# A key block, a gate block, eight convolution taps and a norm moved between places and engines

## The chip, the cores and the metric

The kernel runs on one core of a Trainium2 chip. The metric is the device time of one execution in microseconds (us), as the median of several runs.

## The reference

A sequence of 256 tokens of width 1024 goes through two blocks in float32. The first has a gated feed-forward, a latent attention (8 heads) beside a differential attention (4 heads), a second feed-forward and an embedding gate. The second has a recurrence beside a convolution, a cross attention to a memory, a pooling mixer, a second layer of the cross attention, and feed-forwards, each with a layer norm behind it. The parts that matter here, with shapes and types left out:

```python
# recurrence and convolution of the second block
h = x @ w_in
q, f_pre, i_v, g, a, a_gate = split(h)
o = hgrn2_chunked(q, k, i_v, log_f)       # chunks of 32 tokens, state carried along
o = rms(o) * hg_norm_g * silu(g)
u = conv(a * sigmoid(a_gate), cv_w) + cv_b   # 31 taps, causal, per channel
u = silu(layer_norm(u))
y = concat(o, u) @ w_out

# cross attention to the memory, twice
q, k, v = x @ w_q, mem_n @ w_k, mem_n @ w_v
p = softmax(q @ k.T * scale)
x = layer_norm(x + (p @ v) @ w_o)
```

## The kernel before

All weights come as a stream of blocks of 128x1024 float32 (512 KB), in the order of the table LAYOUT, by DMAs that SyncE issues into a ring of seven raw buffers. A product in fp32 is made of three products in fp32r (`three`, L1997 to L1999): high half by high half, low half of the weight by high half of the operand, high half by low half. For this ScalarE rounds each block to its high half (`part_hi`, L637) and VectorE takes the rest (`part_lo`, L1182), five blocks ahead of use, each time that a slot of the ring of halves comes free: `blk()` in the program of an engine is that step. Blocks in the list WHOLE aren't split; TensorE multiplies them in full fp32 (`whole_chunk` L2019, and L2664 for a gate block), which takes four fp32 products of 512 columns for a gate block, two records each in the trace, instead of twelve fp32r products.

The programs of the five engines are written out by hand: each engine works its queue in the written order, and semaphores tie the queues together. There is no scheduler. The places that the change touches:

- **The memory's keys and values.** For the first cross attention (l = 0) sixteen blocks, eight of values and then eight of keys, are multiplied with the normed memory inside the first block of the model, as filling for TensorE (`mem_blocks` of PE, ACT and DVE). Two come ahead of the query projection (qup); the others stand between the transpositions of the latent attention's keys (`turn_heads`, L2506, two times eight) and queries (sixteen), then inside the attention itself, one behind the scores of each of some heads (KV_FILL; KV_FREE is the number ahead of the attention). Four value blocks make a group that is added up in one pair of PSUM banks; ScalarE copies the pair out with two operations (L830) behind the fourth, a key block with one (L826). Both value groups of l = 0 use the banks 6 and 7.
- **The attention's head of the queue.** For each head TensorE makes the scores (`scores`, L2345), VectorE adds the bias and takes the maxima (`softmax_in`, L1548, four operations and a scalar step L1551), ScalarE the exponentials. The second head's scores wait for VectorE's four reads of the first (s_biased).
- **The recurrence.** Behind the twenty blocks of ab_in come the recurrence's scores (L2646), transpositions (L2652), the first gate block (L2664) and then for each of four heads the chunk products (L2680), VectorE's state update (L1893, L1896) and the outputs (L2693). The next gate blocks stand between the heads.
- **The convolution.** VectorE makes all 31 taps for four channel groups, 124 operations (`conv_taps`, L1835 and L1838), in pieces set by the tables `ahead` and `behind_lo` between its other work.
- **The end of a memory attention** (`memory_attention`, twice). The layer norm goes by halves of 128 tokens. VectorE makes the statistics (L1500, L1508, L1510), GpSimd the root (L581), VectorE a factor (L1516) and the second half of the columns (L1517), ScalarE the first half of the columns (`ln_norm`, L791), TensorE transposes (`ln_turn`, L2077), ScalarE applies gain and offset (L799) and rounds to the high part (L804), VectorE takes the low part (`ln_lo`, L1200). The parts of a half are of 1, 1, 2, 2 and 2 chunks.

Of the kernel before, what the change touches and what calls it, by code (L numbers as in the profile page):

```python
# [17 lines left out]
S = 256  # L18
# [39 lines left out]
def ffn_place(kind, n, i=0):  # L58
# [5 lines left out]
    if n < 5:  # L64
# [13 lines left out]
LAYOUT = [("ffn1", FFN_BLOCKS), ("w_in", 12), ("kvup", 1), ("w_dv", 4), ("mem0a", 2), ("qup", 2), ("mem0c", 14),  # L78
          ("w_out", 8), ("ffn2", 4), ("ple_proj", 2), ("ffn2b", FFN_BLOCKS - 4), ("mem1a", 2), ("ple_gate", 8), ("ab_in", 20), ("ab_g", 4), ("mem1b", 4), ("ab_out", 8), ("mem1c", 2), ("xa_q0", 8), ("xa_o0", 8),
# [8 lines left out]
WHOLE = [FIRST["ab_in"] + n for n in (0, 1, *range(10, 16), 20)]  # L88
# [96 lines left out]
def build(nc, x_d, first_d, mem_d, pT, prm_d, id_d, cst_d, late_d, row_d, w_d, out):  # L185
    with ExitStack() as ctx:
# [160 lines left out]
        hg, at = region(at, 2, HALF)  # L347
        ho_rc, ho_ss = rstd[:, 0:2 * HG_HEADS], rstd[:, 2 * HG_HEADS:4 * HG_HEADS]
# [58 lines left out]
        row_in, y_set = sems("row_in y_set")  # L407

# [41 lines left out]
        KV_FREE = 16 - len(KV_FILL)  # L450
# [37 lines left out]
        def k_bank(l, k):  # L488
            return PB[(4 if l == 1 and k < 2 else 6) + (k + (l == 0 and k >= 6)) % 2]

        def k_evacs(l, k):

            if l == 0:
                return 4 + (0 if k < 2 else k if k == 6 else k - 2 if k == 7 else k - 1)
            return 12 + max(k - 1, 0)
# [131 lines left out]
        def _(act):  # L627
# [244 lines left out]
            def memory_attention(l):  # L872
# [22 lines left out]
                ln_x(v, 0, 0, DC)  # L895
                blk()
                ln_norm(v, 1)
# [76 lines left out]
            mem_blocks(0, 0, 2)  # L974
# [12 lines left out]
            for j in range(4):  # L987
                if j % 2 == 0:
                    mem_blocks(0, 2 + j // 2, 3 + j // 2)
# [48 lines left out]

            ends = flat(bsum).rearrange("p (g s) -> p g s", s=HG_CHUNK)[:, :, HG_CHUNK - 1:HG_CHUNK]
            for n in range(20):  # L1040
# [7 lines left out]
                blk()  # L1048
                if 8 <= n < 12:
# [9 lines left out]
                    nc.scalar.activation(hk[:, h, :], hk[:, h, :], ACT.Copy, scale=upper[:, h:h + 1]).then_inc(k_ready, 1)  # L1059
                if 12 <= n < 16:  # L1060
                    done(b)
                    nc.scalar.activation(hq[:, n - 12, :], half(4 + n % 4, 0), ACT.Copy).then_inc(q_evac, 1)
                if n == 19:
                    done(b)
                    for t in range(2):
                        nc.scalar.activation(hv[:, t, :], PB[4 + t][:, :], ACT.Copy).then_inc(v_copy, 1)
                if n == 14:
# [4 lines left out]
                                         ).then_inc(e_ready, 1)  # L1072
            act.wait_ge(sc_ps, 1)
# [3 lines left out]

            for h in range(HG_HEADS):
                if h == HG_HEADS - 2:
                    done(FIRST["ab_g"] + 3)  # L1080
# [7 lines left out]
                for t in range(2):  # L1088
                    w, k = slice(h * P, (h + 1) * P), 2 * h + t
                    nc.scalar.activation(ho_sq_buf[:, t, w], PB[4 + t][:, w], ACT.Square, accum_out=ho_ss[:, k:k + 1]).then_inc(ho_sq, 1)  # L1090
                if 0 < h < HG_HEADS - 1:
# [69 lines left out]
        def _(dve):  # L1161
# [428 lines left out]
            def memory_attention(l):  # L1590
# [27 lines left out]
                ln_lo(v, 0, 0, 2)  # L1618
                ln_stats(v, 1)
                ln_lo(v, 0, 2, 4)  # L1620
# [88 lines left out]
            mem_blocks(0, 2)  # L1709
# [7 lines left out]
            mem_blocks(2, 3)  # L1717
# [6 lines left out]
            mem_blocks(3, 4)  # L1724
# [7 lines left out]
            mem_blocks(4, 5)  # L1732
# [8 lines left out]
            mem_blocks(5, KV_FREE)  # L1741
# [82 lines left out]
            last = [None]  # L1824

            def conv_taps(n):

                for _ in range(min(n, CC * CV_K - sum(taps))):
                    c = [c for c in range(CC) if taps[c] < CV_K and sum(taps) >= comes[c]]
# [9 lines left out]
                    if k < CV_K - 1:  # L1839
# [4 lines left out]
                    taps[c] += 1  # L1844

# [8 lines left out]
            ahead = (0, 0, 2, 1, 3, 0, 0, 0, 0, 0, 0, 27, 8, 0, 1, 11, 0, 0, 4, 4)  # L1854
# [1073 lines left out]
```

## Time and profile before

| what | us |
| --- | --- |
| median of 3 runs | 1244.57 (1243.76 to 1244.69) |
| the profiled execution | 1244.2 |
| its span | 1242.4 |
| TensorE busy | 1233.9 (99%) |
| VectorE busy | 804.0 (65%) |
| ScalarE busy | 655.1 (53%) |
| GpSimd busy | 30.7 (2%) |

The span is the profiled part of the execution. A TensorE record's end is modelled, so its products look as if they overlapped; starts are what to go by. A group of one kind that runs without a break is one row with a count.

### The profile page before, as it was taken

What the parts mean: (1) busy time and instruction counts of PE and PEld (TensorE: products, weight loads), DVE (VectorE), ACT (ScalarE), POOL (GpSimd) and SP (SyncE); (2) the same over time, 40 slices, a digit from 0 to 9 for tenths busy, and PEclk for the clock granted to TensorE, in tenths of its full rate; (3) what the DMA queues carried; (4) which work ended last, traced back from release to release, by engine and by line L of the source; (5) the groups of instructions that cost most, each with busy time, mean ns of one, the idle gap of its engine ahead of it and who ended that gap; (6) DMA issues with size and microseconds to landing.
All of it is one profiled execution on the core that took longest, in us unless ns stands there. A gap on an engine that the chain in (4) does not pass through costs nothing.

```text
span 1242.4 us, 16147 instructions
## 1 busy us (share of the span) xinstructions
PE 1233.9 (99%) x6320; PEld 1047.5 (84%) x6320; DVE 804.0 (65%) x1213; ACT 655.1 (53%) x991; POOL 30.7 (2%) x36
## 2 busy tenths in 40 slices
PE   9999999999999999999999999999999999999997
PEld 7888888888888888899978888888888888888886
DVE  5655556878757555578999765655557675755455
ACT  7555546668574444464536745544445754644442
POOL 0000000010000000000001000000001000000000
PEclk9999999999999999999999999999999999999999
DMA  9755556452355555544344634655555443565540
GB/s 368 275 184 176 191 181 199 157 197 84 113 175 185 187 189 189 186 163 175 114 170 159 215 119 170 204 186 186 189 187 167 170 153 121 198 223 188 187 168 34
DMA packets 60890, 219.95 MB, mean 177 GB/s; under 512 B 6672, under 2 KB 8208, under 8 KB 60176
## 3 DMA queue, kind: packets, MB, share of 16 engines
q1 hardware_dynamic: 60528, 218.55, 51.9%
q8 instruction: 50, 0.82, 0.3%
q10 hardware_dynamic: 288, 0.39, 0.1%
q14 instruction: 24, 0.20, 0.1%
HBM read 217.86 MB, written 1.05 MB: 176 GB/s over the span
## 4 chain that ended last, share of the span: by engine, by line
PE 99%; DVE 0%; DMA 0%; issue 0%; ACT 0%; DVEq 0%
PE bank L1997 27%; PE bank L1999 27%; PE bank L1998 27%; PE bank L2049 2%; PE bank L2019 2%; PE bank L2248 2%; PE bank L2050 1%; PE bank L2397 1%; PE bank L2358 1%; PE bank L2218 1%; PE bank L2369 1%; PE bank L2390 1%; PE bank L2352 1%; PE bank L2030 1%; PE bank L2140 0%; PE bank L2105 0%
## 5 line engine op out<-in xcount | busy, mean ns | idle before, releaser
L1182 DVE TENSOR_TENSOR w_lo<-w_raw,w_hi 128x1024 fp32r<-128x1024 f32 x385 | 471.2, 1228 | 346.8 <-ACT w_hi L637 345.5
L637 ACT ACTIVATE w_hi<-w_raw 128x1024 fp32r<-128x1024 f32 x385 | 406.3, 1059 | 429.5 <-PE bank L1999 407.0
L1997 PE MATMUL bank<-w_hi,x_hl 128*128 128x512 f32 (+2 forms) x908 | 356.4, 393 | 0.1
L1999 PE MATMUL bank<-w_hi,x_hl 128*128 128x512 f32 (+2 forms) x908 | 351.5, 387 | 0.0
L1998 PE MATMUL bank<-w_lo,x_hl 128*128 128x512 f32 (+2 forms) x908 | 351.2, 387 | 0.0
L1999 PEld LDWEIGHTS bank<-w_hi,x_hl 128*128 128x128 f32 x908 | 170.5, 188 | 34.6
L1997 PEld LDWEIGHTS bank<-w_hi,x_hl 128*128 128x128 f32 x908 | 170.6, 188 | 33.9 <-issue 0.5
L1998 PEld LDWEIGHTS bank<-w_lo,x_hl 128*128 128x128 f32 x908 | 170.7, 188 | 33.0
L1997 PE MATMUL bank<-w_hi,h_hi 128*128 128x512 f32 (+1 forms) x364 | 141.9, 390 | 0.0
L1999 PE MATMUL bank<-w_hi,h_lo 128*128 128x512 f32 (+1 forms) x364 | 141.3, 388 | 0.0
L1998 PE MATMUL bank<-w_lo,h_hi 128*128 128x512 f32 (+1 forms) x364 | 141.2, 388 | 0.0
L1999 PEld LDWEIGHTS bank<-w_hi,h_lo 128*128 128x128 f32 x364 | 68.3, 188 | 14.0
L1998 PEld LDWEIGHTS bank<-w_lo,h_hi 128*128 128x128 f32 x364 | 68.4, 188 | 13.7
L1997 PEld LDWEIGHTS bank<-w_hi,h_hi 128*128 128x128 f32 x364 | 68.3, 188 | 13.6
L1838 DVE SCALAR_TENSOR_TENSOR arena<-arena,prm 128x256 f32<-128x256 f32 x120 | 49.6, 478 | 0.1
L2049 PE MATMUL bank<-x_hl,w_hi 128*128 128x512 f32 x128 | 46.6, 407 | 0.0
L1997 PE MATMUL bank<-m_hi,w_hi 128*128 128x256 f32 x128 | 37.7, 295 | 0.0
L1997 PE MATMUL bank<-x_hl,w_hi 128*128 128x256 f32 x128 | 36.6, 286 | 0.0
L1999 PE MATMUL bank<-x_hl,w_lo 128*128 128x256 f32 x128 | 36.2, 283 | 0.0
L1998 PE MATMUL bank<-x_hl,w_hi 128*128 128x256 f32 x128 | 36.2, 283 | 0.0
L1998 PE MATMUL bank<-m_lo,w_hi 128*128 128x256 f32 x128 | 36.2, 283 | 0.0
L1999 PE MATMUL bank<-m_hi,w_lo 128*128 128x256 f32 x128 | 36.2, 283 | 0.0
(322 smaller groups left out, 1379.0 us busy)
## 6 DMA issues: line engine op xcount, KB each, us to landing
w_raw<-weights_d SPq DMA_DIRECT2D x394, 512.0 KB, 3.3
arena<-ln_rows_d SPq DMA_DIRECT2D x3, 1024.0 KB, 5.5
arena<-weights_d SPq DMA_DIRECT2D x4, 512.0 KB, 5.4
arena<-late_d SPq DMA_DIRECT2D x1, 1056.0 KB, 6.2
arena<-first_d SPq DMA_DIRECT2D x2, 512.0 KB, 5.7
xs<-x_d SPq DMA_DIRECT2D x2, 512.0 KB, 6.5
kv_mem<-mem_d SPq DMA_DIRECT2D x1, 1024.0 KB, 12.0
out_d<-kv_mem SPq DMA_DIRECT2D x3, 256.0 KB, 2.1
```

The costliest lines, as they stand in the source:

```text
L637: nc.scalar.activation(w_hi[:, slot(b), :], w_raw[:, b % RAW, :], ACT.Copy).then_inc(hi_ready, 1)
L1182: nc.vector.tensor_tensor(w_lo[:, slot(b), :], w_raw[:, b % RAW, :], w_hi[:, slot(b), :].bitcast(F32), ALU.subtract).then_inc(lo_ready, 1)
L1838: ins = nc.vector.scalar_tensor_tensor(conv[:, c, :], src, w, conv[:, c, :], ALU.mult, ALU.add)
L1997: nc.tensor.matmul(out, wh, xh, start=start, stop=False, skip_group_check=True)
L1998: nc.tensor.matmul(out, wh, xl, start=False, stop=False, skip_group_check=True)
L1999: return nc.tensor.matmul(out, wl, xh, start=False, stop=stop, skip_group_check=True)
L2019: ins = nc.tensor.matmul(out, w_raw[:, b % RAW, k * P:(k + 1) * P], x[:, k, 0, :], start=k == 0, stop=k == TILES - 1)
L2030: ins = nc.tensor.matmul(outs[w], w_raw[:, (b + w) % RAW, k * P:(k + 1) * P], x[:, k, 0, :], start=k == 0, stop=k == TILES - 1, skip_group ...
L2049: nc.tensor.matmul(bank[:, :], wh, flat(x_hl[:, k, :, :]), start=k == 0, stop=k == TILES - 1, skip_group_check=True)
L2050: return nc.tensor.matmul(bank[:, 0:S], wl, x_hl[:, k, 0, :], start=False, stop=k == TILES - 1, skip_group_check=True)
L2218: ins = nc.tensor.matmul(PB[t][:, :], xa[:, c, t * P:(t + 1) * P], wa[:, b, o], start=c == 0 and kind == "high", stop=c == 7 and kind == " ...
L2248: ins = nc.tensor.transpose(PB[2 + k][:, at:at + P], hf[:, t, (2 * k + j) * P:(2 * k + j + 1) * P], ident)
```

## The change

Four edits, and counts of semaphores that follow from them.

1. The last key block of l = 0 leaves its place behind the attention's transpositions and comes as a table entry of its own, mem0d, behind ab_in. On TensorE it stands behind the recurrence's value products, ahead of the recurrence's scores. KV_FREE goes from 9 to 8, and each `mem_blocks` call ahead of the attention begins and ends one block earlier. The fills inside the attention stay where they are and take the key blocks one number lower.
2. The first gate block leaves WHOLE: it is split and multiplied by twelve fp32r products.
3. ScalarE makes the last two of the 31 taps for each channel group (`make_taps`, products alone) into two buffers, and VectorE adds these with two operations over all four groups (`add_taps`, 128x1024). VectorE's remaining 116 taps are spread anew. VectorE's `blk()` at n = 15 moves to n = 16, one more comes behind the masked scores, and ScalarE's at n = 15 moves behind a copy.
4. At the end of both memory attentions ScalarE's norm of the second half comes ahead of the first `blk()`, and VectorE takes three low parts of the first half ahead of the second half's statistics instead of two, and one behind them instead of two.

```diff
-LAYOUT = [... ("w_dv", 4), ("mem0a", 2), ("qup", 2), ("mem0c", 14),
+LAYOUT = [... ("w_dv", 4), ("mem0a", 1), ("qup", 2), ("mem0c", 14),
-          ... ("ab_in", 20), ("ab_g", 4), ...
+          ... ("ab_in", 20), ("mem0d", 1), ("ab_g", 4), ...
-WHOLE = [FIRST["ab_in"] + n for n in (0, 1, *range(10, 16), 20)]
+WHOLE = [FIRST["ab_in"] + n for n in (0, 1, *range(10, 16))]
-        KV_FREE = 16 - len(KV_FILL)
+        KV_FREE = 15 - len(KV_FILL)
@@ ScalarE, memory_attention @@
                 ln_x(v, 0, 0, DC)
+                ln_norm(v, 1)
                 blk()
-                ln_norm(v, 1)
                 blk()
                 ln_x(v, 1, 0, DC)
@@ ScalarE, recurrence's blocks @@
+            def make_taps(pieces):
+                for j, c in pieces:
...
+                    nc.scalar.activation(tap_buf[j][:, c, :], ub[:, c, k:k + S], ACT.Copy, scale=col("cv_w", c * CV_K + k)
+                                         ).then_inc(tap_made, 1)
+            TAP_AT = {4: [(0, 0), (0, 1), (1, 0), (1, 1)], 5: [(0, 2), (1, 2)], 7: [(0, 3), (1, 3)]}
...
                 if n == 19:
...
+                    mem_blocks(0, 15, 16)
@@ VectorE, memory_attention @@
-                ln_lo(v, 0, 0, 2)
+                ln_lo(v, 0, 0, 3)
                 ln_stats(v, 1)
-                ln_lo(v, 0, 2, 4)
+                ln_lo(v, 0, 3, 4)
                 ln_norm(v, 1)
                 ln_lo(v, 0, 4, NX)
@@ VectorE, recurrence's blocks @@
+            def add_taps(lo, hi):
+                for j in range(lo, hi):
...
+                    nc.vector.tensor_tensor(flat(conv), flat(conv), flat(tap_buf[j]), ALU.add).then_inc(tap_added, 1)
-            ahead = (0, 0, 2, 1, 3, 0, 0, 0, 0, 0, 0, 27, 8, 0, 1, 11, 0, 0, 4, 4)
+            ahead = (0, 0, 2, 1, 3, 0, 0, 0, 3, 0, 0, 18, 8, 0, 1, 11, 0, 0, 5, 6)
+            add_ahead = {8: (0, 2)}
...
             masked_scores()
-            conv_taps(9)
+            blk()
+            conv_taps(4)
@@ TensorE @@
-            mem_blocks(0, 0, 2)
+            mem_blocks(0, 0, 1)
...
-            mem_blocks(0, 2, 3)
+            mem_blocks(0, 1, 2)
             turn_heads(kf, 4, 0, 4, k_t)
-            mem_blocks(0, 3, 4)
+            mem_blocks(0, 2, 3)
             turn_heads(kf, 4, 4, 8, k_t)
-            mem_blocks(0, 4, 8)
+            mem_blocks(0, 3, 7)
             turn_heads(qf, 0, 0, 8, q_t)
-            mem_blocks(0, 8, KV_FREE)
+            mem_blocks(0, 7, KV_FREE)
...
+            mem_blocks(0, 15, 16)
             pe.wait_ge(hk_ready, 2)
...
             pe.wait_ge(v_copy, 2)
+            pe.wait_ge(mem_evac, 14)
             output_gate(0)
```

The lines of the changed kernel stand some 5 to 50 higher: L1997 to L1999 are L2045 to L2047 there, L2506 is L2556, L1500 is L1528, L1200 is L1228, L1182 is L1210, L1516 and L1517 are L1544 and L1545.

TensorE at the border of the two value groups, from the fourth block's last three products on. Before (m_hi and m_lo are the halves of the normed memory; L2506 transposes keys of the latent attention):

```order
L1997 MATMUL bank<-w_hi,m_hi 128x512
L1998 MATMUL bank<-w_lo,m_hi 128x512
L1999 MATMUL bank<-w_hi,m_lo 128x512
L2506 MATMUL bank<-ident,kv_mem 96x128 [waits k_evac]
L2506 MATMUL bank<-ident,kv_mem 96x128 x7
L1997 MATMUL bank<-w_hi,m_hi 128x512 [waits lo_ready,mem_evac]
L1998 MATMUL bank<-w_lo,m_hi 128x512
```

After, in the same place:

```order
L2045 MATMUL bank<-w_hi,m_hi 128x512
L2046 MATMUL bank<-w_lo,m_hi 128x512
L2047 MATMUL bank<-w_hi,m_lo 128x512
L2045 MATMUL bank<-w_hi,m_hi 128x512 [waits lo_ready,mem_evac]
L2046 MATMUL bank<-w_lo,m_hi 128x512
```

The eight transpositions stand ahead of the fourth block now, and the product that waits for the copy (mem_evac) follows the fourth block directly.

TensorE from the last value block of the recurrence to the chunk products. Before (L2646 scores, L2652 transpositions, L2664 the gate block in full fp32, L2680 chunk products):

```order
L1997 MATMUL bank<-w_hi,x_hl 128x512
L1998 MATMUL bank<-w_lo,x_hl 128x512
L1999 MATMUL bank<-w_hi,x_hl 128x512
L2646 MATMUL bank<-arena 128x128 [waits hk_ready]
L2646 MATMUL bank<-arena 128x128 x7
L2652 MATMUL bank<-ident,arena 128x128 [waits hk_ready]
L2652 MATMUL bank<-ident,arena 128x128 x7
L2664 MATMUL bank<-w_raw,xs 128x512 [waits raw_in4,v_copy]
L2664 MATMUL bank<-w_raw,xs 128x512 x3
L2680 MATMUL bank<-arena 128x128 [waits sc_ready,kend_tr]
```

After, from the last products of the key block that has come in between (L2697 scores, L2703 transpositions, then the gate block's first products out of twelve):

```order
L2045 MATMUL bank<-m_hi,w_hi 128x256
L2046 MATMUL bank<-m_lo,w_hi 128x256
L2047 MATMUL bank<-m_hi,w_lo 128x256
L2697 MATMUL bank<-arena 128x128 [waits hk_ready]
L2697 MATMUL bank<-arena 128x128 x7
L2703 MATMUL bank<-ident,arena 128x128 [waits hk_ready]
L2703 MATMUL bank<-ident,arena 128x128 x7
L2045 MATMUL bank<-w_hi,x_hl 128x512 [waits lo_ready,mem_evac,v_copy]
L2046 MATMUL bank<-w_lo,x_hl 128x512
L2047 MATMUL bank<-w_hi,x_hl 128x512
```

The gate block's products are now fp32r, wait for the low halves of its weights and also for the key block's copy.

VectorE at the end of the first memory attention, from the first half's low parts on. Before (x_hl holds high and low parts, tokst the statistics):

```order
L1200 TENSOR_TENSOR x_hl<-xs,x_hl 128x128 [waits xh_ready] x2
L1500 BN_STATS tokst<-bank 128x6 [waits block_done]
L1508 BN_AGGR tokst<-tokst 128x2 [waits vec_chain]
L1510 TENSOR_SCALAR tokst<-tokst 128x1 [waits vec_chain]
L1200 TENSOR_TENSOR x_hl<-xs,x_hl 128x2x128 [waits xh_ready] x2
L1516 TENSOR_SCALAR tokst<-tokst 128x1 [waits rooted]
L1517 TENSOR_SCALAR xs<-bank,tokst 128x4x128
L1200 TENSOR_TENSOR x_hl<-xs,x_hl 128x2x128 [waits xh_ready]
L1182 TENSOR_TENSOR w_lo<-w_raw,w_hi 128x1024 [waits hi_ready] x2
L1200 TENSOR_TENSOR x_hl<-xs,x_hl 128x128 [waits xh_ready] x2
```

After:

```order
L1228 TENSOR_TENSOR x_hl<-xs,x_hl 128x128 [waits xh_ready] x2
L1228 TENSOR_TENSOR x_hl<-xs,x_hl 128x2x128 [waits xh_ready]
L1528 BN_STATS tokst<-bank 128x6 [waits block_done]
L1536 BN_AGGR tokst<-tokst 128x2 [waits vec_chain]
L1538 TENSOR_SCALAR tokst<-tokst 128x1 [waits vec_chain]
L1228 TENSOR_TENSOR x_hl<-xs,x_hl 128x2x128 [waits xh_ready]
L1544 TENSOR_SCALAR tokst<-tokst 128x1 [waits rooted]
L1545 TENSOR_SCALAR xs<-bank,tokst 128x4x128
L1228 TENSOR_TENSOR x_hl<-xs,x_hl 128x2x128 [waits xh_ready]
L1210 TENSOR_TENSOR w_lo<-w_raw,w_hi 128x1024 [waits hi_ready] x2
L1228 TENSOR_TENSOR x_hl<-xs,x_hl 128x128 [waits xh_ready] x2
```

The third low part has moved ahead of the second half's statistics; the rest keeps its order.

## Rows read from the trace of the kernel before

**Rows 1.** Page, chain that ended last: share of the span by engine

```profile
PE 99%; DVE 0%; DMA 0%; issue 0%; ACT 0%; DVEq 0%
```

**Rows 2.** TensorE's waits: line, engine waited for, us in total, times, longest

```profile
PE bank L1997 <- DVE x_hl L1200: 0.4, 2, 0.2
```

**Rows 3.** Timeline, TensorE, between value groups: start, us, engine, line, operation, tiles, count

```profile
257.63 0.39 PE L1999 MATMUL bank<-w_hi,m_lo 128*128 128x512 f32 x1
...
258.71 0.50 PE L1997 MATMUL bank<-w_hi,m_hi 128*128 128x512 f32 x1
259.04 0.40 PE L1998 MATMUL bank<-w_lo,m_hi 128*128 128x512 f32 x1
```

**Rows 4.** Timeline, ScalarE, same place (in brackets: idle before, releaser)

```profile
258.06 1.09 ACT L830 ACTIVATE kv_mem<-bank 128x512 f32<-128x512 f32 x2 [1.36 <-PE bank L1999]
```

**Rows 5.** Timeline, TensorE, ahead of the attention's scores

```profile
269.51 0.39 PE L1999 MATMUL bank<-w_hi,m_lo 128*128 128x512 f32 x1
...
274.24 0.28 PE L1999 MATMUL bank<-m_hi,w_lo 128*128 128x256 f32 x1
...
278.59 0.71 PE L2345 MATMUL bank<-arena 64*128 64x256 f32 x4
```

**Rows 6.** Timeline, VectorE, same place

```profile
272.00 1.23 DVE L1182 TENSOR_TENSOR w_lo<-w_raw,w_hi 128x1024 fp32r<-128x1024 f32 x1 [2.41 <-ACT w_hi L637]
275.92 1.23 DVE L1182 TENSOR_TENSOR w_lo<-w_raw,w_hi 128x1024 fp32r<-128x1024 f32 x1 [2.69 <-ACT w_hi L637]
```

**Rows 7.** Timeline, TensorE, gate block ahead of the recurrence

```profile
635.26 3.60 PE L2664 MATMUL bank<-w_raw,xs 128*128 128x512 f32 x8
638.79 0.72 PE L2680 MATMUL bank<-arena 32*128 32x128 f32 x14
```

**Rows 8.** Timeline, VectorE, scan among the convolution's taps

```profile
612.22 2.29 DVE L1864 TENSOR_TENSOR_SCAN arena<-kv_mem,arena 128x1024 f32<-128x1024 f32 x1 [0.48 <-ACT arena L1047]
```

**Rows 9.** Timeline, TensorE, end of the first memory attention

```profile
764.59 0.39 PE L1998 MATMUL bank<-h_lo,x_hl 128*128 128x512 f32 x1
764.82 0.39 PE L1999 MATMUL bank<-h_hi,x_hl 128*128 128x512 f32 x1
765.38 0.50 PE L1997 MATMUL bank<-h_hi,x_hl 128*128 128x512 f32 x1 [0.17 <-DVE x_hl L1200]
...
768.03 0.39 PE L1999 MATMUL bank<-w_hi,x_hl 128*128 128x512 f32 x1
768.36 1.09 PE L2077 MATMUL bank<-ident,xs 128*128 128x128 f32 x8
...
770.78 0.50 PE L1997 MATMUL bank<-h_hi,x_hl 128*128 128x512 f32 x1
```

**Rows 10.** Timeline, VectorE, same end

```profile
763.86 0.70 DVE L1500 BATCH_NORM_STATS2 tokst<-bank 128x6 f32<-128x512 f32 x1 [0.28 <-PE bank L1999]
...
764.91 0.41 DVE L1200 TENSOR_TENSOR x_hl<-xs,x_hl 128x256 fp32r<-128x256 f32 x1
...
765.92 0.21 DVE L1516 TENSOR_SCALAR tokst<-tokst 128x1 f32<-128x1 f32 x1
...
769.30 1.23 DVE L1182 TENSOR_TENSOR w_lo<-w_raw,w_hi 128x1024 fp32r<-128x1024 f32 x1 [0.40 <-ACT w_hi L637]
770.44 0.49 DVE L1200 TENSOR_TENSOR x_hl<-xs,x_hl 128x128 fp32r<-128x128 f32 x2
```

**Rows 11.** Timeline, ScalarE, same end

```profile
763.98 0.42 ACT L804 ACTIVATE x_hl<-xs 128x256 fp32r<-128x256 f32 x1
...
767.55 0.76 ACT L791 ACTIVATE xs<-bank,tokst 128x512 f32<-128x512 f32 x1
768.21 1.05 ACT L637 ACTIVATE w_hi<-w_raw 128x1024 fp32r<-128x1024 f32 x1
```

**Rows 12.** Timeline, GpSimd, roots of the first and the second half

```profile
759.61 0.54 POOL L581 TENSOR_TENSOR tokst<-tokst 128x1 f32<-128x1 f32 x1 [64.05 <-DVE tokst L1510]
765.07 0.65 POOL L581 TENSOR_TENSOR tokst<-tokst 128x1 f32<-128x1 f32 x1 [4.93 <-DVE tokst L1510]
```

More of the change, by code:

```diff
@@ L347, in build @@
         hg, at = region(at, 2, HALF)
+        TAP_MADE = 2
+        tap_bufs = [ag, flat(hg).rearrange("p (c s) -> p c s", s=S)]
+        tap_buf = [tap_bufs[i] for i in (0, 1)]
+        tap_last = [max([i for i in range(j) if tap_buf[i] is tap_buf[j]], default=-1) for j in range(TAP_MADE)]
         ho_rc, ho_ss = rstd[:, 0:2 * HG_HEADS], rstd[:, 2 * HG_HEADS:4 * HG_HEADS]
@@ L1823, in _ @@
             taps, made, comes = [0] * CC, [0] * CC, (0, 6, 12, 26)
-            last = [None]
+            last, added = [None], [0]
             def conv_taps(n):
-                for _ in range(min(n, CC * CV_K - sum(taps))):
-                    c = [c for c in range(CC) if taps[c] < CV_K and sum(taps) >= comes[c]]
+                if n:
+                    dve.wait_ge(tap_added, added[0])
+                for _ in range(min(n, CC * (CV_K - TAP_MADE) - sum(taps))):
+                    c = [c for c in range(CC) if taps[c] < CV_K - TAP_MADE and sum(taps) >= comes[c]]
                     c = min(c, key=lambda i: (i == last[0], taps[i]))
@@ L1844, in conv_taps @@
                     taps[c] += 1
+            def add_taps(lo, hi):
+                for j in range(lo, hi):
+                    dve.wait_ge(tap_made, max(7, CC * (j + 1)))
+                    dve.wait_ge(tap_added, added[0])
+                    for c in range(CC):
+                        dve.wait_ge(vec_chain, made[c])
+                    nc.vector.tensor_tensor(flat(conv), flat(conv), flat(tap_buf[j]), ALU.add).then_inc(tap_added, 1)
+                    added[0] = j + 1
             def masked_scores():
@@ L1880, in _ @@
                     blk()
-                if n != 1:
+                if n not in (1, 15):
                     blk()
+                if n == 16:
+                    blk()
+                add_taps(*add_behind.get(n, (0, 0)))
                 conv_taps(behind_lo[n])
             masked_scores()
-            conv_taps(9)
+            blk()
+            conv_taps(4)
             for h in range(HG_HEADS):
@@ L2317, in mem_blocks @@
                             pe.wait_ge(mem_evac, k_evacs(l, n))
+                        if l == 0 and n == 6:
+                            pe.wait_ge(s_max, 10)
                         if l == 0 and n == 7:
-                            pe.wait_ge(s_max, 10)
+                            pe.wait_ge(q_evac, HG_HEADS)
                         chunk(b, k_bank(l, n)[:, 0:S], m_hi, m_lo)
@@ L2581, in _ @@
                 else:
-                    pe.wait_ge(mem_evac, 12)
+                    pe.wait_ge(mem_evac, 11)
                     pe.wait_ge(do_rows, 1)
@@ L2621, in _ @@
                 if n in (2, 3):
-                    pe.wait_ge(mem_evac, 11 + n)
+                    pe.wait_ge(mem_evac, 10 + n)
                 if 4 <= n < 12 and n % 2 == 0:
@@ L2848, in weight_stream @@
            for l in range(2)]
-    parts["mem0a"], parts["mem0c"] = mem[0][:2], mem[0][2:]
+    parts["mem0a"], parts["mem0c"], parts["mem0d"] = mem[0][:1], mem[0][1:15], mem[0][15:]
     at = 0
```

51 lines of the change are left out of this document (34 added, 17 removed).

## The prediction

> **What bounds the kernel now.** I read the chain of waits first. TensorE is 99% of the chain that ended last [rows 1]: whatever the other engines do, the time is the length of TensorE's row of products plus the places where it has to stop. So I read next who it waits for. The list of its waits has three entries; the one that bears on this change is a product at L1997 held by VectorE's low halves (x_hl, L1200), twice, 0.4 us together [rows 2]. That list counts only time beyond the modelled end of the product before, so for every place that the change touches I measured from start to start instead: one 512-column fp32r product follows the other after 0.23 us (764.59 to 764.82 [rows 9]), and a larger step is a stop. An edit on VectorE or ScalarE therefore costs nothing unless it makes such a stop, and gains nothing unless it removes one. The sum is made against the profiled execution's 1244.2 us (span 1242.4), which is 0.4 below the median of 1244.57; I add the 0.4 at the end.
>
> **The moved key block.** Its 24 products of 256 columns are the same ahead of the attention and behind the recurrence's values, so on TensorE it is a zero, apart from switches of at most 0.1 between product forms. Its 512 KB load and its split into halves move with it, past the loads and splits of everything in between: in SP's queue, on ScalarE and on VectorE each block between comes one position earlier, five blocks ahead of use, which hurts nobody. What the move does cost is that every block before the attention slides forward by one against the transpositions, and that makes two stops.
>
> *First stop.* The last block of value group 0 is followed by the first of group 1, which writes the same two banks and must wait for ScalarE's copy of them. Before, eight transpositions stood between the two: last product 257.63, next group 258.71 [rows 3]. ScalarE began the first of its two copies at 258.06 and both took 1.09 [rows 4], so the first was over at some 258.66, just in time. After, the two blocks are neighbours. The next product could follow after 0.23, but comes after 1.03 to 1.08: a wait of 0.80 to 0.85. After a stop the first product takes 0.33 (258.71 to 259.04) instead of 0.23 [rows 3], 0.10 more, and some 0.05 of the old 1.08 may itself have been a wait, since the copy ended there, which goes. **+0.90** (0.80 to 0.95). Without the copy in the way it would be nothing.
>
> *Second stop.* The scores of the second head wait for VectorE to read the scores of the first (L1548, four reads). Those reads stand in VectorE's queue behind the split (L1182) of the block fetched for the slot just freed, and that split stands behind ScalarE's half of it, which stands behind the copies of the block just multiplied. Before, the block just multiplied was the key block: last product 274.24 and second scores 278.59, so 4.35 of other products lay between [rows 5]; VectorE began the split at 275.92 [rows 6], 1.68 after that last product, and TensorE went on 2.67 after that, without room to spare. After, the block just multiplied is the last value block. Its last product (269.51 [rows 5]) was followed by a split only at 272.00 [rows 6], 2.49 later, since ScalarE has two 512-column copies to make first. So the second scores can come 2.49 + 2.67 = 5.16 after the last product, and TensorE reaches them after 4.35: **+0.80** (0.7 to 0.9). All the work from there on has its old spacing, so I count it once.
>
> **The gate block split.** Before, the whole block runs from 635.26 to the recurrence's first products at 638.79, 3.53 [rows 7]. After, there are 12 fp32r products, of which the first behind transpositions takes 0.33 as above: 0.33 + 11 x 0.23 = 2.86. That is 0.67 less, with a switch of some 0.1 between forms at either end: **-0.70** (-0.60 to -0.75). The split adds one L637 and one L1182 some five blocks earlier, both in idle time of their engines. TensorE waits there now for the moved block's copy as well (mem_evac 14), queued on ScalarE behind the copies of hv; the transpositions and scores in between, about 1.4 us, hide it.
>
> **The taps.** VectorE loses eight steps on 128x256, for which the nearest row is L1200 of that size with 0.41 [rows 10], and gets two additions of the size of L1182, 1.23 each [rows 6]: -3.3 + 2.5. The additions stand ahead of the scan, where VectorE waited 0.48 for ScalarE's logarithm anyway [rows 8]; that wait hides a lateness of up to 0.48. On ScalarE the eight tap steps are no longer than that, and lie in its idle time between blocks. Behind the masked scores VectorE now has a split and four taps (1.2 + 1.6) instead of nine taps (3.7): 0.9 less, while TensorE's way to the same point gets 0.7 shorter. So the first head's state is not later than before. I take **0**, and 0.3 either way as the bound.
>
> **The ends of the memory attentions.** Before, TensorE stops at 764.82 to 765.38, 0.33 over its step, for a low half, and at 768.03 to 768.36, 0.10, for ScalarE's norm [rows 9]. The change brings both forward. But three low parts now stand ahead of the second half's statistics. The third needs ScalarE's high part, made from 763.98 for 0.42 [rows 11], so VectorE's L1200 (0.41) runs from 764.43, and the statistics, which began at 763.86 [rows 10], begin at 764.78 to 764.84: 0.92 later, since VectorE's operations overlap a little. GpSimd's root follows them: 765.07 for 0.65 [rows 12] becomes 765.99 to 766.53 or 766.64, by its two durations (0.54 and 0.65). L1516 (0.21 [rows 10]) ends at 766.75 to 766.87, and there ScalarE starts the norm. The norm was to gain by being ahead of a split; now two splits stand behind it in a row. Norm to split is 0.66 (767.55 to 768.21 [rows 11]) and a half split of 1.05, handing over 0.1 before its end as the norm of 0.76 does, takes 0.95, so the two halves begin at 767.5 and 768.4 and the second is done at 769.5. VectorE's two L1182 begin at 768.56 and, 1.14 after that (the step from L1182 to L1200 at 769.30 and 770.44 [rows 10]), at 769.70, and the low half that TensorE needs comes another 1.14 later, at 770.84 to 770.94 against 770.44. TensorE started the second half at 770.78 [rows 9]; it starts 0.40 to 0.50 later. What it gained at the two earlier stops is waited away here. **+0.43** for each end; both ends have the same instructions and the same wait (the entry with count 2 [rows 2]): +0.86 (0.78 to 1.00).
>
> A rule speaks on the root. The row shows 0.65 while VectorE's L1200 (764.91, 0.41 [rows 10]) ran over its start, and 0.54 with VectorE idle [rows 12]. The Trainium skill ("SBUF — State Buffer", section "SBUF: two separate sides") says that a VectorE operation with two SBUF inputs and a GpSimd operation that reads SBUF lock each other out for a whole instruction; by that the root would have ended no sooner than 765.32 + 0.54 = 765.86, and it ended at 765.72. By the rule each end would cost 0.14 more and the sum would be 0.3 higher; I go by the rows.
>
> **Sum:** 0.90 + 0.80 - 0.70 + 0.86 = +1.86, so 1246.1 by the profiled execution and **1246.4** by the median. The bounds of the terms (+1.53 to +2.25) with the 0.3 of the taps either way give 1245.8 to 1247.1.
>
> **Rivals.**
> *A: the ends do what they are arranged for.* If VectorE's statistics don't wait for the third part (ScalarE's high part earlier than in the rows), the stops of 0.33 and 0.10 go and nothing comes back: 2 x -0.43 instead of +0.86, sum +0.14, 1244.7. For it: ScalarE's norm is clearly late before. Against it: the 0.92 is read from rows of the very instructions that are exchanged.
> *B: the stops ahead of the attention are hidden.* This needs ScalarE's copies to begin sooner than 0.43 after the last product. Sum -0.70 + 0.86 = +0.16, 1244.7; with A too, -1.56, 1243.0, which is still within the bound of no change. Against it: the copies' place behind the last product is the same code.
> *C: slower.* The stop at the second scores comes again at the scores of the third and fourth head and the first of the next kind, because VectorE stays behind by one split. Each repeat costs 0.80: one gives +2.66, 1247.2, and three +4.3, 1248.8. It decides as soon as VectorE's lag isn't taken up by TensorE's own stop. For it: there was no room at the second scores before. Against it: the stop moves TensorE and leaves VectorE, so the next scores should find it in time.
> *D: the change doesn't do what it says at the gate.* The split block's halves come late, so the 0.70 is waited: +2.56, 1247.1.
>
> **How the numbers follow.** A difference under 0.2% (2.5 us) is about what a measurement of this kernel can't tell from none: no change is 1242.1 to 1247.1. My forecast has a chance of 0.64, A 0.09, B 0.08 (with both at once in it), C 0.14, D 0.05. Faster needs more than A and B together: 0.02. Slower is C, half of D and the upper tail of the forecast, 0.18. The same: 0.80. The range leaves out the upper part of C and the case of A and B together: 1244.6 to 1247.5.
>
> **What would show it.** First stop: ScalarE's copy ends just before the first product of value group 1, which comes about 1.1 after the product before it. Second stop: about 5.2 between the last product of the last value block and the second scores. Ends: second-half statistics 0.9 later, the root with them, two L637 in a row and two L1182 in a row, and a TensorE stop of about 1.1 before the second half's first product, with none at the two places before. Gate: 2.9 between the transpositions and the recurrence. Wrong would be a stop of TensorE at later heads' scores, in the recurrence, or at the convolution's transpositions.

## The result, and the profile after

The changed kernel takes 1246.93 us, the median of 15 runs (1246.19 to 1247.27), against 1244.32 us for the kernel before (15 runs, 1243.76 to 1244.77): a ratio of 1.002 (95% interval 1.0014 to 1.0027), 2.6 us slower. The profiled execution, the longest of the fifteen, took 1247.27 us with a span of 1245.3.

The page of the changed kernel, its row of busy times and its chain of waits by engine:

```profile
PE 1232.8 (99%) x6324; PEld 1047.8 (84%) x6324; DVE 804.1 (65%) x1208; ACT 658.9 (53%) x1000; POOL 31.1 (2%) x36
...
PE 95%; DMA 2%; DVE 1%; ACT 1%; SPq 0%; issue 0%; POOL 0%; DVEq 0%; ACTq 0%
```

TensorE is still busy for 99% and 1.1 us less than before, while the span is 2.9 us longer. Its share of the chain fell from 99% [rows 1] to 95%: it stops for others now. The list of its waits names them (line, engine waited for, us in total, times, longest):

```profile
PE bank L2045 <- DVE x_hl L1228: 2.0, 2, 1.0
...
PE bank L2045 <- ACT kv_mem L835: 0.7, 1, 0.7
PE bank L2045 <- DVE w_lo L1210: 0.7, 1, 0.7
PE bank L2395 <- DVE small L1576: 0.6, 1, 0.6
PE bank L2045 <- ACT arena L1109: 0.2, 1, 0.2
```

Before, the row for x_hl had 0.4 in two waits [rows 2]. It has 2.0 now: these are the two ends. The value copy (kv_mem) and the reads of the first head's scores (small) are the two new stops that the prediction named. The rows for ACT arena (0.2) and for w_lo (0.7) were not in it.

**First stop.** TensorE, timeline at the border of the value groups, then ScalarE:

```profile
259.23 0.39 PE L2047 MATMUL bank<-w_hi,m_lo 128*128 128x512 f32 x1
260.31 0.50 PE L2045 MATMUL bank<-w_hi,m_hi 128*128 128x512 f32 x1 [0.69 <-ACT kv_mem L835]
```

```profile
259.66 1.08 ACT L835 ACTIVATE kv_mem<-bank 128x512 f32<-128x512 f32 x2 [1.36 <-PE bank L2047]
```

From product to product it is 1.08 us. ScalarE begins its copies 0.43 after the last product, as in [rows 4].

**Second stop.** TensorE at the last value product and at the second scores, then VectorE's split in between:

```profile
272.87 0.39 PE L2047 MATMUL bank<-w_hi,m_lo 128*128 128x512 f32 x1
...
278.02 1.14 PE L2395 MATMUL bank<-arena 64*128 64x256 f32 x8 [0.63 <-DVE small L1576]
```

```profile
275.36 1.22 DVE L1210 TENSOR_TENSOR w_lo<-w_raw,w_hi 128x1024 fp32r<-128x1024 f32 x1 [4.18 <-ACT w_hi L642]
```

The split begins 2.49 and the second scores begin 5.15 after the last value product; by the rows of before it was to be 2.49 and 5.16.

**Gate.** TensorE, the gate block's first product and the chunk products:

```profile
637.47 0.48 PE L2045 MATMUL bank<-w_hi,x_hl 128*128 128x512 f32 x1
...
640.40 0.72 PE L2732 MATMUL bank<-arena 32*128 32x128 f32 x14
```

It is 2.93 from 637.47 to 640.40, where [rows 7] have 3.53.

**Ends.** The first one, TensorE, VectorE, ScalarE, GpSimd, to be held against [rows 9 to 12]:

```profile
766.71 0.40 PE L2047 MATMUL bank<-h_hi,x_hl 128*128 128x512 f32 x1
766.95 0.39 PE L2045 MATMUL bank<-h_hi,x_hl 128*128 128x512 f32 x1
...
769.50 0.39 PE L2047 MATMUL bank<-w_hi,x_hl 128*128 128x512 f32 x1
769.74 1.03 PE L2125 MATMUL bank<-ident,xs 128*128 128x128 f32 x8
...
771.77 0.40 PE L2047 MATMUL bank<-w_hi,x_hl 128*128 128x512 f32 x1
773.18 0.51 PE L2045 MATMUL bank<-h_hi,x_hl 128*128 128x512 f32 x1 [1.02 <-DVE x_hl L1228]
```

```profile
766.67 0.69 DVE L1528 BATCH_NORM_STATS2 tokst<-bank 128x6 f32<-128x512 f32 x1
...
767.71 0.42 DVE L1228 TENSOR_TENSOR x_hl<-xs,x_hl 128x256 fp32r<-128x256 f32 x1
768.56 0.21 DVE L1544 TENSOR_SCALAR tokst<-tokst 128x1 f32<-128x1 f32 x1 [0.43 <-POOL tokst L586]
...
770.57 2.36 DVE L1210 TENSOR_TENSOR w_lo<-w_raw,w_hi 128x1024 fp32r<-128x1024 f32 x2 [0.74 <-ACT w_hi L642]
772.84 0.49 DVE L1228 TENSOR_TENSOR x_hl<-xs,x_hl 128x128 fp32r<-128x128 f32 x2
```

```profile
768.81 0.78 ACT L796 ACTIVATE xs<-bank,tokst 128x512 f32<-128x512 f32 x1 [0.23 <-DVE tokst L1544]
769.49 2.00 ACT L642 ACTIVATE w_hi<-w_raw 128x1024 fp32r<-128x1024 f32 x2
```

```profile
767.87 0.66 POOL L586 TENSOR_TENSOR tokst<-tokst 128x1 f32<-128x1 f32 x1 [5.83 <-DVE tokst L1538]
```

The two earlier stops are gone (steps of 0.24 at 766.71 and at 769.50 where there were 0.56 and 0.33), and the second half's first product comes 1.41 after the product before it. Behind the norm (768.81) stand two splits in one row, and behind them two on VectorE, and the low part at 772.84 that TensorE waits for.

**A stop in the recurrence.** TensorE at the last head's chunk products and at the memory block behind them:

```profile
654.69 0.72 PE L2732 MATMUL bank<-arena 32*128 32x128 f32 x14
655.58 0.39 PE L2045 MATMUL bank<-m_hi,w_hi 128*128 128x256 f32 x1 [0.17 <-ACT arena L1109]
```

The step is 0.89 where it was 0.65 before: a stop of 0.24 for ScalarE's Silu. At the convolution's transpositions the step is 1.07 (before 0.91), 0.16 more.

Put together from TensorE's starts in both traces, from 137 us on, past the first loads: two stops ahead of the attention +1.67, gate and moved block -0.78, a stop ahead of the next memory block and the convolution's transpositions +0.3, two ends +1.01, in all +2.2. The rest of the span's 2.9, 0.7, lies in the first 40 us.

### The profile page after: what moved, and what is told of

Read it like the earlier page. It is cut to its first block, busy times and chain, and to the rows that moved or that the text cites. A ratio compares the mean times of both kernels' runs of the same rounds, so it can differ in the third digit from the quotient of the medians.

```text
span 1245.3 us, 16191 instructions
## 1 busy us (share of the span) xinstructions
PE 1232.8 (99%) x6324; PEld 1047.8 (84%) x6324; DVE 804.1 (65%) x1208; ACT 658.9 (53%) x1000; POOL 31.1 (2%) x36
## 4 chain that ended last, share of the span: by engine, by line
PE 95%; DMA 2%; DVE 1%; ACT 1%; SPq 0%; issue 0%; POOL 0%; DVEq 0%; ACTq 0%
PE bank L2045 27%; PE bank L2047 26%; PE bank L2046 26%; PE bank L2097 2%; PE bank L2067 2%; PE bank L2296 2%; PE bank L2098 1%; PE bank L2447 1%; PE bank L2408 1%; DMA w_raw<-weights_d 1%; PE bank L2419 1%; PE bank L2402 1%; PE bank L2440 1%; PE bank L2078 1%; DMA arena<-first_d 1%; DVE w_lo L1210 0%
## 5 line engine op out<-in xcount | busy, mean ns | idle before, releaser
L1210 DVE TENSOR_TENSOR w_lo<-w_raw,w_hi 128x1024 fp32r<-128x1024 f32 x386 | 472.0, 1228 | 347.9 <-ACT w_hi L642 346.8
L2045 PE MATMUL bank<-w_hi,x_hl 128*128 128x512 f32 (+2 forms) x912 | 358.1, 393 | 0.7 <-DVE w_lo L1210 0.7
L2047 PE MATMUL bank<-w_hi,x_hl 128*128 128x512 f32 (+2 forms) x912 | 353.1, 387 | 0.0
L2045 PEld LDWEIGHTS bank<-w_hi,x_hl 128*128 128x128 f32 x912 | 171.4, 188 | 34.9 <-issue 1.4
L2047 PEld LDWEIGHTS bank<-w_hi,x_hl 128*128 128x128 f32 x912 | 171.2, 188 | 34.9
L2045 PE MATMUL bank<-w_hi,h_hi 128*128 128x512 f32 (+1 forms) x364 | 141.9, 390 | 0.0
L2047 PE MATMUL bank<-w_hi,h_lo 128*128 128x512 f32 (+1 forms) x364 | 141.3, 388 | 0.0
L2047 PEld LDWEIGHTS bank<-w_hi,h_lo 128*128 128x128 f32 x364 | 68.3, 188 | 14.0
L2045 PEld LDWEIGHTS bank<-w_hi,h_hi 128*128 128x128 f32 x364 | 68.3, 188 | 13.7
L1868 DVE SCALAR_TENSOR_TENSOR arena<-arena,prm 128x256 f32<-128x256 f32 x112 | 46.5, 478 | 0.1
L2045 PE MATMUL bank<-m_hi,w_hi 128*128 128x256 f32 x128 | 37.7, 294 | 0.2 <-ACT arena L1109 0.2
L2045 PE MATMUL bank<-x_hl,w_hi 128*128 128x256 f32 x128 | 36.6, 286 | 0.0
L2047 PE MATMUL bank<-x_hl,w_lo 128*128 128x256 f32 x128 | 36.2, 283 | 0.0
L2047 PE MATMUL bank<-m_hi,w_lo 128*128 128x256 f32 x128 | 36.2, 283 | 0.0
```

What stands on the lines that cost most here:

```text
L1210: nc.vector.tensor_tensor(w_lo[:, slot(b), :], w_raw[:, b % RAW, :], w_hi[:, slot(b), :].bitcast(F32), ALU.subtract).then_inc(lo_ready, 1)
L1868: ins = nc.vector.scalar_tensor_tensor(conv[:, c, :], src, w, conv[:, c, :], ALU.mult, ALU.add)
L2045: nc.tensor.matmul(out, wh, xh, start=start, stop=False, skip_group_check=True)
L2047: return nc.tensor.matmul(out, wl, xh, start=False, stop=stop, skip_group_check=True)
```

## The experiments

Each is the changed kernel with one edit, if nothing else is said. Medians are to be held against the kernel before in the same session, which had 1244.2 to 1244.4 us, and the changed kernel's 1246.93. The traces give a second number, which leaves out the first loads: from the first product behind the transpositions near 137 us to TensorE's last product it is 1098.5 to 1098.6 us in the three traces of the kernel before and 1100.8 in the two of the changed kernel.

**The ends undone.**

```diff
                 ln_x(v, 0, 0, DC)
-                ln_norm(v, 1)
                 blk()
+                ln_norm(v, 1)
                 blk()
...
-                ln_lo(v, 0, 0, 3)
+                ln_lo(v, 0, 0, 2)
                 ln_stats(v, 1)
-                ln_lo(v, 0, 3, 4)
+                ln_lo(v, 0, 2, 4)
```

> The changed kernel with the ends of both memory attentions as before (ScalarE's norm of the second half behind the first block's split, two low parts ahead of the statistics). Theory: the new order of the ends costs 0.5 us at each, so 1.0 comes back: 1245.9 us; the stops of 0.33, 0.10 and 0.09 at each end are there again and the one of 1.19 ahead of the second half's first product is gone. Rival: the new order is worth what it was arranged for, and the loss is elsewhere: without it the kernel is 0.9 to 1.0 slower, 1247.9 us.

Measured: 1245.49 us (ratio to before 1.001, 1.0002 to 1.0019), 1.4 less than the changed kernel, 1.0 by the traces past the first loads. The stops of 0.33, 0.10 and 0.10 are back. So the new ends are a loss; the rival falls.

**Only one half of it.** Two kernels tell which part of the ends costs: one keeps ScalarE's norm in its new place and gives VectorE its old order, the other keeps VectorE's new order and gives ScalarE its old one.

```diff
 norm_only: VectorE
-                ln_lo(v, 0, 0, 3)
+                ln_lo(v, 0, 0, 2)
                 ln_stats(v, 1)
-                ln_lo(v, 0, 3, 4)
+                ln_lo(v, 0, 2, 4)
 low_only: ScalarE
-                ln_norm(v, 1)
                 blk()
+                ln_norm(v, 1)
                 blk()
```

> The changed kernel with VectorE's low parts as before (two ahead of the second half's statistics), so that of the ends only ScalarE's norm is moved. Theory: the statistics are 0.9 us earlier than in the changed kernel, the norm runs at once, but two splits in a row keep VectorE's low half of the second half 0.1 to 0.2 later than in the kernel before: 0.35 less at each end, 1246.2 us, with a stop of 0.3 to 0.4 ahead of the second half. Rival: the moved norm alone makes the whole loss: 1246.9 us.

> The changed kernel with ScalarE's norm behind the first split as before, so that of the ends only the third low part is moved. Theory: the late statistics are hidden by that split, TensorE's stop only moves from the third part to the transpositions, and the end takes as long as before: 0.5 less at each end, 1245.9 us. Rival: the statistics' delay of 0.9 us is the loss by itself: 1246.9 us.

Measured: 1246.02 us for the norm alone (ratio 1.0012, 1.0003 to 1.0021), 1245.88 us for the low parts alone (1.001, 1.0001 to 1.0019): 0.9 and 1.0 less than the changed kernel, 0.65 and 0.97 by the traces. TensorE at the second half's first product, in the kernel with the norm alone, with VectorE's two splits ahead of the low part:

```profile
771.27 0.39 PE L2047 MATMUL bank<-w_hi,x_hl 128*128 128x512 f32 x1
771.92 0.50 PE L2045 MATMUL bank<-h_hi,x_hl 128*128 128x512 f32 x1 [0.25 <-DVE x_hl L1228]
```

```profile
769.30 2.36 DVE L1210 TENSOR_TENSOR w_lo<-w_raw,w_hi 128x1024 fp32r<-128x1024 f32 x2 [1.16 <-ACT w_hi L642]
771.58 0.49 DVE L1228 TENSOR_TENSOR x_hl<-xs,x_hl 128x128 fp32r<-128x128 f32 x2
```

In the kernel with the low parts alone, at the transpositions and at the second half:

```profile
768.66 0.40 PE L2047 MATMUL bank<-w_hi,x_hl 128*128 128x512 f32 x1
769.41 1.09 PE L2125 MATMUL bank<-ident,xs 128*128 128x128 f32 x8 [0.35 <-ACT xs L796]
...
771.50 0.40 PE L2047 MATMUL bank<-w_hi,x_hl 128*128 128x512 f32 x1
771.83 0.50 PE L2045 MATMUL bank<-h_hi,x_hl 128*128 128x512 f32 x1
```

With the norm alone the first stop (0.33) is there as before, the one at the transpositions is gone, and the second half comes 0.65 after its predecessor, 0.42 over the step; the low part stands behind two splits in one row. From the first product behind the first half's transpositions to the second half's first product it is 8.76 us, where it was 8.58 before and is 9.08 in the changed kernel. With the low parts alone TensorE runs ahead and waits 0.52 at the transpositions for the norm, which stands behind a split again; from there all is as before, and the same stretch takes 8.58. So neither part alone makes the 0.5: the late statistics cost nothing while the norm is held up by a split anyway, and the norm ahead of the split sets two splits in a row ahead of what TensorE needs next. With both, the statistics begin 0.89 later against TensorE than with the norm alone, but the norm only 0.31 later, since with the norm alone it stood behind ScalarE's last high part; the row of two splits is 0.33 later, which is the step from 8.76 to 9.08.

**Transpositions between the value groups.**

```diff
 TensorE; ScalarE's copies and splits follow
-            mem_blocks(0, 1, 2)
+            mem_blocks(0, 1, 3)
             turn_heads(kf, 4, 0, 4, k_t)
-            mem_blocks(0, 2, 3)
+            mem_blocks(0, 3, 4)
             turn_heads(kf, 4, 4, 8, k_t)
-            mem_blocks(0, 3, 7)
+            mem_blocks(0, 4, 7)
```

> The changed kernel with the second and third value block ahead of the first key transpositions together, and the fourth between the two transpositions of keys, so that eight transpositions stand again between the two value groups. Theory: the step of 1.08 us between the groups is ScalarE's copy of the banks, and transpositions in that place hide it: 0.9 less, 1246.0 us, the second stop at the scores stays (5.15 us between the last value product and the second scores). Rival: the copies are late for another reason (ScalarE's queue), the stop only moves to the transpositions or to the next group: 1246.9 us.

Measured: 1246.11 us (ratio 1.0014, 1.0005 to 1.0023), 0.8 less (0.85 by the traces). TensorE at the border of the groups:

```profile
258.41 0.39 PE L2047 MATMUL bank<-w_hi,m_lo 128*128 128x512 f32 x1
258.64 1.03 PE L2556 MATMUL bank<-ident,kv_mem 128*96 128x128 f32 x8
259.49 0.50 PE L2045 MATMUL bank<-w_hi,m_hi 128*128 128x512 f32 x1
```

The step is the transpositions' own time, as before, and the row for kv_mem is gone from the list of waits. The second stop is unchanged.

**Reads ahead of the split.**

```diff
 VectorE
-            mem_blocks(4, KV_FREE)
+            mem_blocks(4, KV_FREE - 1)
             for i in range(NH + 3):
                 if i < NH:
                     softmax_in(i, HEADS[i])
+                if i == 0:
+                    mem_blocks(KV_FREE - 1, KV_FREE)
```

> The changed kernel with VectorE's reads of the first head's scores ahead of the split of the last value block's successor. Theory: the second scores wait for nothing but that split in VectorE's queue: 0.8 less, 1246.1 us, 4.4 instead of 5.15 us between the last value product and the second scores. Rival: the wait is handed on, since the split and all behind it come some 1.7 us later and a key block's products then wait for their low halves: 1246.9 us.

Measured: 1246.10 us (ratio 1.0014, 1.0005 to 1.0023), 0.8 less (0.69 by the traces). TensorE at the last value product and the second scores (the first four of the last row), and VectorE from the first read on:

```profile
272.76 0.39 PE L2049 MATMUL bank<-w_hi,m_lo 128*128 128x512 f32 x1
...
277.21 1.14 PE L2397 MATMUL bank<-arena 64*128 64x256 f32 x8
```

```profile
274.28 0.42 DVE L1576 CUSTOM_DVE_ANT_0 kv_mem<-bank,xs 128x256 f32<-128x256 f32 x1 [3.21 <-PE bank L2397]
...
275.86 1.22 DVE L1210 TENSOR_TENSOR w_lo<-w_raw,w_hi 128x1024 fp32r<-128x1024 f32 x1
```

The second scores follow 4.45 after the last value product. The split begins at 275.86 instead of 275.36 and nobody waits for it.

**The wait for the taps put earlier.** ScalarE's Silu of the gate now has two waits ahead of it, and in ScalarE's queue the load of the function table stands between them: in the changed kernel the table load carries the wait for the gate's last block, and the Silu the one for the taps. Before, the table load carries none. ScalarE before, then in the changed kernel:

```profile
650.02 1.28 ACT L1082 ACT_TABLE_LOAD   x1
651.97 1.09 ACT L1082 ACTIVATE arena<-bank 128x512 f32<-128x512 f32 x2 [0.67 <-PE bank L1999]
```

```profile
653.63 1.28 ACT L1109 ACT_TABLE_LOAD   x1 [2.03 <-PE bank L2047]
654.93 1.09 ACT L1109 ACTIVATE arena<-bank 128x512 f32<-128x512 f32 x2
```

Before, the table load (1.28) ran while ScalarE waited for TensorE; after, it begins only when TensorE is done, and the Silu comes 1.3 later in relation to it. The wait for the taps had been met more than 50 us earlier; VectorE's two additions in the changed kernel:

```profile
597.60 2.54 DVE L1883 TENSOR_TENSOR arena<-arena 128x1024 f32<-128x1024 f32 x2
```

The experiment moves that wait (the call that goes with it makes no taps):

```diff
 ScalarE
-            make_taps([])
+            act.wait_ge(tap_added, 2)
             for h in range(HG_HEADS):
                 if h == HG_HEADS - 2:
-                    act.wait_ge(tap_added, 2)
                     done(FIRST["ab_g"] + 3)
```

> The changed kernel with ScalarE's wait for the tap additions (tap_added) put ahead of the loop over the four heads instead of ahead of the gate's Silu. Theory: the two waits in a row put one of them on ScalarE's table load, which took 1.28 us after the last gate block instead of before it; with one wait less the load is hidden again, TensorE's stop of 0.24 us ahead of the next key block goes and the convolution's transpositions wait 0.1 to 0.2 less: 0.3 to 0.4 less, 1246.6 us. Rival: the Silu is late for the additions themselves or for TensorE, and nothing changes: 1246.9 us.

Measured: 1246.62 us (ratio 1.0017, 1.0008 to 1.0026), 0.3 less, also by the traces. ScalarE there:

```profile
651.63 1.28 ACT L1108 ACT_TABLE_LOAD   x1
653.63 1.09 ACT L1108 ACTIVATE arena<-bank 128x512 f32<-128x512 f32 x2 [0.71 <-PE bank L2046]
```

The load is back in the gap. TensorE's stop ahead of the memory block is gone, and with it one of 0.2 at the convolution's transpositions, whose last taps VectorE makes behind the work that needs the Silu.

On what the load costs, the row has 1.28 us from its start to its end, and the Silu begins 0.02 after that where it waits for nothing else (653.63 + 1.28 = 654.91). The Trainium skill ("ScalarE: Activation LUTs", section "What ACT_TABLE_LOAD costs") gives about 1283 ns for the load and a drain of about 1380 ns beside it. The first number agrees; by the second TensorE's stop would have been longer by as much, and no row here shows it: between the load's end (654.91) and the Silu (654.93) there is no room for it.

**The gate whole again.**

```diff
-WHOLE = [FIRST["ab_in"] + n for n in (0, 1, *range(10, 16))]
+WHOLE = [FIRST["ab_in"] + n for n in (0, 1, *range(10, 16), 21)]
```

> The changed kernel with the first gate block whole again, multiplied in full fp32. Theory: the split is worth the difference of the products alone, 2.8 to 2.9 us instead of 3.5 to 3.6 from the transpositions to the first chunk products, so this is 0.7 to 0.8 slower than the changed kernel, 1247.7 us. Rival: the gain is given back behind it, since the first head's state on VectorE sets the time there, and the kernel is as fast as the changed one: 1246.9 us.

Measured: 1246.94 us (10 runs, 1246.72 to 1247.73; ratio to before 1.0023, 1.0013 to 1.0032): by the medians no difference, which is the rival's number. By the traces it is slower, 3.53 against 2.93 at the place itself:

```profile
637.51 3.60 PE L2715 MATMUL bank<-w_raw,xs 128*128 128x512 f32 x8
641.04 0.72 PE L2732 MATMUL bank<-arena 32*128 32x128 f32 x14
```

From 137 us to TensorE's last product the whole gate takes 0.64 longer than the split one, so the gain isn't given back behind it. The medians don't show it; the first 40 us, which the next runs are about, vary by as much from trace to trace. The gate's worth rests on the traces alone.

**The first 40 us.** In both kernels the same loads and splits stand there, but the trace of the changed kernel stops for a low half at 28 us (the row w_lo above). Both kernels were traced again, unchanged:

> The kernel before, unchanged, looked at a second time. In its first trace TensorE stopped 0.24 us for the low half of a block at 27.8 us, in the traces of the changed kernel and its variants 0.6 to 0.9 us there, and ScalarE's ninth split started 2 us later. Theory: chance of the first loads, so this trace shows a start like theirs or in between. Rival: the start of the changed kernel is later in every execution, and this trace shows the start of the first one again (ninth split at 20.5 us).

> The kernel before, a third look at its first 40 us. If the later start of the changed kernel is chance, one of the looks at the kernel before shows the ninth split at 22 us or later; if it belongs to the changed kernel, it is at 20.5 to 21.1 us again.

> The changed kernel, unchanged, a second look. If its later start is chance, the ninth split may be at 20.5 to 21.1 us here; if it belongs to the kernel, it is at 22.2 to 22.7 us again. The stops at the value groups (1.08 us from product to product), at the second scores (5.15 us) and at the ends (1.42 us) are the same in either case.

Measured: the ninth split of ScalarE, which waits for its load, begins at 20.5, 21.1 and 22.1 us in three traces of the kernel before, at 22.7 and 21.6 in two of the changed one (21.6 lies between the figures that were to decide), and between 20.5 and 22.7 in its variants, all of which have the same start. The third trace of the kernel before has the stop too, in its list of waits:

```profile
PE bank L1997 <- DVE w_lo L1182: 0.5, 1, 0.5
```

So it comes in both kernels, and among traces with the same start TensorE's time at 137 us differs by up to 1.0 us. Whether it is more frequent in the changed kernel isn't settled: TensorE's start at a fixed product near 137 us is on average 0.4 later in the ten traces of the changed kernel and its variants than in the three of before, with values that overlap (136.7 to 137.7 and 136.8 to 137.1).

**All places mended.** The three edits above together, and at the ends the norm's new place and VectorE's new order, but only one split of each engine between the norm and the second half:

```diff
 ScalarE
                 ln_norm(v, 1)
                 blk()
-                blk()
                 ln_x(v, 1, 0, DC)
                 blk()
+                blk()
 VectorE
                 ln_lo(v, 0, 4, NX)
                 blk()
-                blk()
                 ln_lo(v, 1)
                 blk()
+                blk()
```

> The changed kernel with the transpositions between the value groups, the first head's reads ahead of the split, the wait for the taps ahead of the heads, and at the ends one split of ScalarE and of VectorE between the norm and the second half instead of two, the other two behind it. Theory: the three mended places give 0.8, 0.8 and 0.3 us, the ends give 0.5 each back and 0.5 each on top, since the second half's low part stands behind one split: 4 less than the changed kernel, 1243.0 us, which is 1.3 under the kernel before. Rival: the split that is put off comes too late for TensorE, with a stop of 0.5 to 1 us some five blocks later at each end: 1244 to 1245 us.

Measured: 1242.72 us (11 runs, 1242.28 to 1243.28; ratio to before 0.9986, 0.9977 to 0.9995), 4.2 less than the changed kernel and 1.7 less than the kernel before (4.1 and 1.9 by the traces). TensorE at the first end, at the transpositions and at the second half:

```profile
767.60 0.39 PE L2048 MATMUL bank<-w_hi,x_hl 128*128 128x512 f32 x1
767.83 1.03 PE L2126 MATMUL bank<-ident,xs 128*128 128x128 f32 x8
...
769.86 0.39 PE L2048 MATMUL bank<-w_hi,x_hl 128*128 128x512 f32 x1
770.17 0.50 PE L2046 MATMUL bank<-h_hi,x_hl 128*128 128x512 f32 x1
```

Both steps are within 0.1 of the product's own, and the end's stretch takes 7.96 (8.58 before). The splits that were put off make nobody wait. What is left in TensorE's list of waits is in the first 30 us.

## Why the prediction was right

It said 1246.4 us in a range of 1244.6 to 1247.5 and was 0.5 under the measured 1246.93, which is inside. Some of that closeness is luck: the forecast stood on 1244.57, the median of 3 runs, and the 15 runs of the kernel before gave 1244.32. The difference itself was put at 1.86 and is 2.6, so it was missed by 0.75. Point by point:

- **First and second stop**: 0.90 + 0.80 predicted, 1.67 measured. The steps from product to product were 1.08 (1.03 to 1.08) and 5.15 (5.16). Two experiments that put something else in the place took them away, one each.
- **Gate and moved block**: -0.70 predicted for the two, -0.78 measured, of which 0.64 are the gate's by the run with the whole block; the rest, by subtraction, is in the switches of form around the moved one. The scores and transpositions that were to hide the moved block's copy take 2.58, not 1.4; TensorE has no wait there.
- **Ends**: +0.43 each predicted, +0.50 and +0.51 measured. The chain was the right one. The root took 0.66, the longer of the two durations, which gives the upper bound of 0.50; the two ends together, 1.01, are just over the bound of 1.00. The root ended at 768.53, while VectorE's L1228 ran from 767.71 for 0.42. By the rule of the locked port in the Trainium skill ("SBUF — State Buffer", section "SBUF: two separate sides") it would have ended no sooner than 768.13 + 0.54 = 768.67, so the trace again shows some delay (0.12 over the 0.54 of VectorE idle) but not a whole instruction's. GpSimd's times are rough in the profile, so this doesn't decide on the rule.
- **Taps**: 0 with 0.3 either way; +0.3 measured, and this is the step that was wrong in its reason. The working went through the operations on VectorE and ScalarE and left out the wait that the change adds ahead of ScalarE's Silu. Its condition had long been met, so it looked free, but it shifted another wait onto the table load. The stop in the recurrence and the longer step at the convolution's transpositions are two of the things that the prediction itself named as signs of being wrong. Its step of 0.41 for a tap, taken from L1200, is low too: the page of the kernel before has 478 ns for L1838, the tap itself; that alone would not have changed the zero.
- **Rivals**: A, B and D are out by the terms above. C, the stop repeated at later heads, didn't come: the list of waits has one wait at L2395, as reasoned, since TensorE's own stop gives VectorE the time back.
- **Range and chances**: the forecast of no change by 0.2% was at its edge: 2.6 us are 0.21%. That 2.5 us can't be told from none was wrong: the interval of the ratio, 1.0014 to 1.0027, leaves out 1, so the changed kernel is slower, and steps of 0.8 us could be told apart in the experiments. The sum lacked the taps' 0.3 and some 0.4 of the first loads, which can't be told from chance.

## What to carry to other kernels

Where one engine is busy nearly all the time, an edit on another engine is worth only the stop that it makes or removes, and the steps from start to start of the busy engine priced each stop that had been thought of to 0.1 us before anything was run; the stop that had not been thought of, behind the table load, cost 0.3. An operation that is brought forward in a queue moves those behind it closer together: look at what now stands in a row ahead of the next thing that is waited for, since here the second split in the row took back more than the norm had gained. A wait whose condition has long been met can still cost: it takes the place of another wait on its instruction, and that one then holds up what stands ahead, a table load here.

## What the runs showed that was not expected

- A second wait ahead of the Silu held the table load of 1.28 us back until the Silu's other condition, TensorE's last product, was met; with the second wait elsewhere the load ran in the gap.
- The first 30 us, in which the splits wait for their 512 KB loads, vary by up to 2.2 us in the start of the ninth split and by up to 1.0 us in TensorE's start at 137 us, over the changed kernel and its variants, whose first instructions are the same.
